# A depthwise convolution's taps on VectorE alone instead of on VectorE and GpSimd

**Trace summary.** How to read it: one execution, slowest core, us unless ns; L and a number is a source line. 1 busy time by engine, 2 the same in 40 slices (tenths; PEclk the granted TensorE clock), 3 DMA queues, 4 the chain that set the end, 5 groups by cost and what they waited for, 6 DMA issues and landing times.

```text
span 504.9 us, 9144 instructions; the slowest of 8 cores (500.4 to 504.9 us)
## 1 busy us (share of the span) xinstructions
PE 474.2 (94%) x3840; PEld 454.6 (90%) x3840; DVE 193.6 (38%) x561; ACT 132.9 (26%) x278; POOL 71.5 (14%) x122
## 2 busy tenths in 40 slices
PE   1769999999999999999999999988999999999995
PEld 1769999677898999999999999978998999999995
DVE  2553976677422423223223323533112332322322
ACT  2664532554251311111112412302003111111110
POOL 2443782000103910000000200000110000000000
PEclk9979999999999999999999999999999999999999
DMA  7957941322089999999999999998899599830002
GB/s 189 296 198 243 288 141 73 134 80 84 1 256 330 331 341 341 338 338 319 327 338 340 344 341 332 318 319 292 268 295 293 171 321 278 289 132 1 1 1 42
DMA packets 21432, 118.22 MB, mean 234 GB/s; under 512 B 2192, under 2 KB 6544, under 8 KB 8208
## 3 DMA queue, kind: packets, MB, share of 16 engines
q1 hardware_dynamic: 20672, 116.01, 70.9%
q10 hardware_dynamic: 720, 1.64, 1.0%
HBM read 117.10 MB, written 0.53 MB: 233 GB/s over the span
## 4 chain that ended last, share of the span: by engine, by line
PE 88%; DMA 4%; DVE 2%; ACT 2%; SPq 1%; issue 1%; DVEq 0%
PE ps L460 45%; PE ps L704 15%; PE ps L465 13%; PE ps L796 6%; DMA ring<-wstream 4%; PE ps L666 3%; PE ps L761 1%; PE ps L562 1%; PE ps L651 1%; PE ps L573 1%; PE ps L539 1%; SPq L337 1%; ACT L1001 1%; DVE tB L1312 0%; DVE hn L1199 0%
## 5 line engine op out<-in xcount | busy, mean ns | idle before, releaser
L460 PE MATMUL ps<-hn,ring 128*128 128x130 f32 (+1 forms) x1920 | 226.4, 276 | 1.5 <-issue 0.9
L460 PEld LDWEIGHTS ps<-hn,ring 128*128 128x128 f32 x1920 | 220.4, 191 | 2.4 <-issue 1.2
L704 PE MATMUL ps<-hid,ring 128*128 128x130 f32 x704 | 85.6, 275 | 1.5 <-DVE hid L1233 1.5
L704 PEld LDWEIGHTS ps<-hid,ring 128*128 128x128 f32 x704 | 81.9, 191 | 1.8 <-issue 1.8
L1005 ACT ACTIVATE tC<-tG,par 128x130 f32<-128x130 f32 x44 | 21.8, 495 | 148.6 <-DVE tG L1222 148.6
L1222 DVE TENSOR_TENSOR tG<-ps,rstdN 128x132 f32<-128x132 f32 (+1 forms) x44 | 12.9, 294 | 120.2 <-PE ps L460 115.6
L460 PE MATMUL ps<-hf,ring 128*128 128x162 f32 (+1 forms) x192 | 30.7, 325 | 17.2 <-DVE hf L1041 10.1
L460 PEld LDWEIGHTS ps<-hf,ring 128*128 128x128 f32 x192 | 29.4, 215 | 18.5 <-issue 10.1
L429 POOL TENSOR_TENSOR ssum<-ssum,sq 128x130 f32<-128x130 f32 (+1 forms) x21 | 9.7, 464 | 218.7 <-ACT sq L985 217.9
L1097 DVE SCALAR_TENSOR_TENSOR acc<-a,par,acc 128x132 f32<-128x132 f32 x100 | 30.6, 372 | 0.0
L796 PE MATMUL ps<-u,ring 128*128 128x130 f32 x256 | 28.8, 275 | 0.0
(11 more groups left out here) (168 smaller groups left out, 448.0 us busy)
## 6 DMA issues: line engine op xcount, KB each, us to landing
ring<-wstream SPq DMA_DIRECT2D x103, 1024.0 KB, 19.4
xr<-xw SPq DMA_DIRECT2D x2, 896.0 KB, 16.8
bm<-bias ACTq DMA_DIRECT2D x5, 320.0 KB, 2.9
xr<-xw SPq DMA_DIRECT2D x4, 320.0 KB, 8.4
ring<-wstream SPq DMA_DIRECT2D x2, 512.0 KB, 8.1
bm<-bias SPq DMA_DIRECT2D x3, 320.0 KB, 10.5
x<-xw SPq DMA_DIRECT2D x1, 528.0 KB, 14.6
wspr<-wsp SPq DMA_DIRECT2D x1, 512.0 KB, 3.9
```

Of the source, the lines that this page charges most:

```text
L460: mm = pe.matmul(out, weights(n, half, k), src[:, k, c0:c1], start=k == 0, stop=k == KB - 1)
L704: mm = pe.matmul(down_bank(m), weights(pair, b % 2, m), hid[:, b % 2, :], start=b == 0 and m % 3 == 0, stop=last)
```

**Starting point.**

- time, median of 3 runs: 507.08 us (506.51 to 507.85)
- profiled execution, its own time: 506.62 us
- its span, slowest core (all cores): 504.9 us (500.4 to 504.9)
- PE busy: 474.2 us, 94%
- VectorE busy: 193.6 us, 38%
- ScalarE busy: 132.9 us, 26%
- GpSimd busy: 71.5 us, 14%
- chain that ended last: PE 88%, DMA 4%, DVE 2%, ACT 2%

**Reference program.**

```python
z = h @ w_in
a_lin, a_gate, q, k, v = jnp.split(z, [...], axis=-1)
a = a_lin * jax.nn.sigmoid(a_gate)
a = causal_dwconv(a, conv_w, conv_b)      # y[t, c] = sum_k w[k, c] * x[t - 30 + k, c] + b[c]
a = jax.nn.silu(layer_norm(a, conv_ln_g, conv_ln_b))
o = chunked_rel_attention(q, k, v, qn_g, kn_g, rel_bias)
return jnp.concatenate([a, o], axis=-1) @ w_out
```

**Change tried.**

`POOL_TAPS` goes. VectorE takes all 30 taps after the first, 120 operations, into `acc`; the groups placed in its program before the last one keep their counts, and the last group takes what is left. The accumulator `accp`, the scratch `tp`, GpSimd's multiplies and adds and VectorE's four joining adds go too, and `conv_mean` waits for VectorE's last tap. GpSimd copies the halo queries as soon as they are normalized.

```diff
-POOL_TAPS = 5
-DVE_TAPS = CB * (TAPS - 1 - POOL_TAPS)
+DVE_TAPS = CB * (TAPS - 1)
...
-            pool.wait_ge(par_in, 16)
-            for n in range(CB * POOL_TAPS):
-                k, m = TAPS - POOL_TAPS + n // CB, n % CB
-                if n < CB:
-                    pool.wait_ge(glu, m + 1)
-                    pool.tensor_scalar(accp[:, m, :], a[:, m, k:k + MIX], col(C_CONVW + m * TAPS + k), None, ALU.mult).then_inc(cp_tap, 1)
-                else:
-                    pool.wait_ge(cp_tap, n)
-                    pool.tensor_scalar(tp[:], a[:, m, k:k + MIX], col(C_CONVW + m * TAPS + k), None, ALU.mult).then_inc(cp_mul, 1)
-                    pool.wait_ge(cp_mul, n - CB + 1)
-                    pool.tensor_tensor(accp[:, m, :], accp[:, m, :], tp[:], ALU.add).then_inc(cp_tap, 1)
-                if n == CB * POOL_TAPS // 2:
-                    pool.wait_ge(hq_zero, 1)
-                    pool.wait_ge(q_norm, 1)
-                    pool.wait_ge(cp_tap, n + 1)
...
+            pool.wait_ge(hq_zero, 1)
+            pool.wait_ge(q_norm, 1)
+            pool.wait_ge(n0_sum, 2 * (KB - 1))
...
             def conv_mean():
-                pe.wait_ge(cv_done, CB)
+                pe.wait_ge(cv_tap, DVE_TAPS)
                 pe.wait_ge(sc_max, NH)
...
             taps(DVE_TAPS)
-            for m in range(CB):
-                dve.wait_ge(cv_tap, DVE_TAPS - CB + m + 1)
-                dve.wait_ge(cp_tap, CB * (POOL_TAPS - 1) + m + 1)
-                dve.tensor_tensor(acc[:, m, :], acc[:, m, :], accp[:, m, :], ALU.add).then_inc(cv_done, 1)
             dve.wait_ge(ln_mean, 1)
```

More of the change, by code:

```diff
@@ L178, in program @@
         r_acc = r_a + 4 * CB * GLU
-        r_accp = r_acc + 4 * CB * MIX
-        r_ath = r_accp + 4 * CB * MIX
+        r_ath = r_acc + 4 * CB * MIX
         r_rstd = r_ath + 4 * NPAIR * MIX
@@ L195, in program @@
         acc = at("acc", r_acc, [P, CB, MIX])
-        accp = at("accp", r_accp, [P, CB, MIX])
         ath = at("ath", r_ath, [P, NPAIR, MIX])
@@ L199, in program @@
         tg = at("tg", r_ath + 672, [P, GLU])
-        tp = at("tp", r_ath + 1344, [P, MIX])
         rstdB = at("rstdB", r_rstd, [P, WIN])
@@ L261, in program @@
         lin_out, gate_out, sig, glu = sem("lin_out"), sem("gate_out"), sem("sig"), sem("glu")
-        cv_first, cv_tap, cp_mul, cp_tap, cv_done = sem("cv_first"), sem("cv_tap"), sem("cp_mul"), sem("cp_tap"), sem("cv_done")
+        cv_first, cv_tap = sem("cv_first"), sem("cv_tap")
         q_raw, q_sq, q_sum, q_ln, q_exp, q_norm = sem("q_raw"), sem("q_sq"), sem("q_sum"), sem("q_ln"), sem("q_exp"), sem("q_norm")
@@ L390, in _ @@
                     pool.tensor_tensor(ssum0[:, c], ssum0[:, c], sqx[:, m % 2, 0:w], ALU.add).then_inc(n0_sum, 1)
-            pool.wait_ge(par_in, 16)
-            for n in range(CB * POOL_TAPS):
-                k, m = TAPS - POOL_TAPS + n // CB, n % CB
-                if n < CB:
-                    pool.wait_ge(glu, m + 1)
-                    pool.tensor_scalar(accp[:, m, :], a[:, m, k:k + MIX], col(C_CONVW + m * TAPS + k), None, ALU.mult).then_inc(cp_tap, 1)
-                else:
-                    pool.wait_ge(cp_tap, n)
-                    pool.tensor_scalar(tp[:], a[:, m, k:k + MIX], col(C_CONVW + m * TAPS + k), None, ALU.mult).then_inc(cp_mul, 1)
-                    pool.wait_ge(cp_mul, n - CB + 1)
-                    pool.tensor_tensor(accp[:, m, :], accp[:, m, :], tp[:], ALU.add).then_inc(cp_tap, 1)
-                if n == CB * POOL_TAPS // 2:
-                    pool.wait_ge(hq_zero, 1)
-                    pool.wait_ge(q_norm, 1)
-                    pool.wait_ge(cp_tap, n + 1)
[L409 to L414, removed]
+            pool.wait_ge(hq_zero, 1)
+            pool.wait_ge(q_norm, 1)
+            pool.wait_ge(n0_sum, 2 * (KB - 1))
+            for r in range(2):
+                rows = slice(HD * r, HD * r + HD)
+                for j, c in ((0, 0), (2, MIX - 2)):
+                    mm = pool.tensor_copy(hq[rows, :, 4 * r + j:4 * r + j + 2], Q[rows, :, c:c + 2])
+            mm.then_inc(hq_in, 1)
+            pool.wait_ge(hq_in, 1)
             pool.wait_ge(h_copy, 1)
```

**Effect.** Slower: a run takes 0.92% more time than it did.

The kernel with the change takes 512.38 us (median of 4 executions), against 507.47 us for the kernel before, measured beside it (4 executions). The ratio is 1.0092, with a 95% interval of 1.0061 to 1.0123, so the change makes the kernel slower by 3.1 to 6.2 us, 4.7 us at the ratio itself. The ratios in this document leave out disturbed executions, here one of the changed kernel of 529.57 us, in which cores 2 and 3 had a mean granted clock of 0.94 against 0.99 on the others; its other three took 511.34 to 513.12 us.

The account below looks back on a forecast made before the run. The prediction took PE to bound the kernel around 130 us, with VectorE just off the chain. PE's standstill before the mean gave 507.1 + 3.8 = 510.9 us, range 509.8 to 513.6 us.

Parts of the forecast that it names:

- The slack is about 1 us: Before the convolution's mean: VectorE's work ended at 131.83 us, PE took up the mean at 132.84 us; twenty taps overrun this.
- Nothing gives the time back: Behind the mean: everything is PE's chain or hangs on it, and next weights wait for slots, so the 3.8 us stay.
- The new gap: PE's predicted standstill of about 3.8 us before the convolution's mean, while VectorE finishes its last group of 32 taps.
- the early one: PE's idle stretch between about 24.5 and 29.6 us in the kernel before, where the granted clock fell to 0.50.
- the risk itself: Behind the new gap: clock falls in the slowest core, adding about 3 us, for 514 us; one chance in five.
- The way to end not slower: At VectorE's last group: without GpSimd's taps it starts about 4 us earlier, hiding the extra taps, for 507.2 us.

**Why the prediction was right, and where a step of it missed.**

The main cause: the change lengthens VectorE's last group of taps from 12 to 32 operations, and TensorE's matmuls for the convolution's mean, which wait for the last of them, come 3.6 to 3.7 us later than before, counted from each core's first value matmul. A kernel with the same change but with the last group back at 12 operations, because the five extra taps per block were left out, took 1.0001 times the time before (0.9977 to 1.0026). One with all 120 taps, twenty of them moved into VectorE's idle time, took 0.9997 times (0.9982 to 1.0013). So neither the work on VectorE nor anything else in the change costs anything that could be measured, only where its end lies. A second part follows from the first: the wait of 3.5 us brought TensorE's granted clock to 0.50, and the matmuls behind it took 1.6 to 2.9 us longer, depending on the core.

- "The slack is about 1 us; a tap more costs 0.27 us, twenty 5.4 us; the four adds go, -0.9 us; TensorE stands for 3.8 us." This held. The group of 32 took 8.62 us where 3.28 + 5.4 = 8.7 us was expected, the wait in the trace is 3.5 us on the slowest core, and the mean comes 3.7 us late. Twelve operations more instead of twenty gave a wait of 1.4 us, as the same sum says, and a ratio of 1.0021 (1.0007 to 1.0035), which the 1.5 us of that sum fit.
- "Nothing gives the time back." This held. From the output projection on, the slowest core needed 361.2 us before and 361.9 us after, and the eight cores 359.7 to 361.7 us before and 359.7 to 361.9 us after.
- "The new gap is shorter than the early one; if it too brings the clock down in the slowest core, some 6 us of matmuls at half speed would add about 3 us; one chance in five." This step missed, in its chance above all. The granted clock fell to 0.50 on all eight cores. It stayed there for 3.4 us on six of them, which added 1.6 to 1.8 us, and for 6.8 us on cores 4 and 6, which added 2.9 us. So the size of 3 us was right for two cores and too large for the other six, the slowest among them. With 1.7 us the sum would have been 507.1 + 3.7 + 1.7 = 512.5 us, beside the 512.38 us measured; the single executions spread too far (511.3 to 513.1 us) for so close an agreement to mean much.
- The chance came from one core of the kernel before, core 3, where TensorE had stood for 5.0 us early in the program. The other cores of the same trace stood for less at the same place, 3.6 us (core 4), 3.8 us (core 1) and 4.0 us (core 0), and the clock fell on all eight. The timeline of TensorE on core 4, with the wait in brackets, and a window of 2 us behind it, with the granted clock as third number from the end:

```profile
26.41 7.87 PE L460 MATMUL ps<-hf,ring 128*128 128x162 f32 x43 [3.60 <-DMA ring<-wstream]
28.00:30.00 2.00, 2.00 (x9) 2.00 (x9) 1.90 (x4) 1.50 (x5) 1.60 (x2) 0.50 0.81 287
```

A wait shorter than the 3.8 us that was forecast had thus already brought the clock to 0.50. The size was to be read there too: it stayed low for 3.4 us on cores 0, 1 and 4 and for 6.8 us on the other five.

- The range, 509.8 to 513.6 us, held the time with some luck. It ended below the 514 us that the risk itself was said to bring. It held because the slowest core, which in the profiled execution started the stage 2 to 3 us later than cores 4 and 6, was one of those with the short stretch at half clock; with 2.9 us the sum is 513.7 us.
- The way to end not slower, that GpSimd's taps had slowed VectorE and would let it reach its last group 4 us earlier, had something true in it that did not count. GpSimd's taps did slow VectorE, but the time came out as longer waits (between 54 and 80 us VectorE stood 4.2 us instead of 2.4 us for the key matmuls): the last group begins 39.1 us after the first value matmul in both kernels (127.72 - 88.6 us, 127.96 - 88.9 us), as ScalarE's exponential sets that moment.

That the slow matmuls are the work of the idle time was shown with 14 matmuls of no use put into the wait. TensorE then stood only 0.4 us, the clock stayed at 1.00 on all eight cores, and the stage was 1.5 to 2.8 us shorter than with the change alone, although the mean came at the same moment. The ratio was 1.0066 (1.0045 to 1.0087). The clock's rows agree with the Trainium skill: "TensorE: Matmul & The Clock Gate", section "What's actually happening", says that the array's clock is held back by default and released by activity, and its states are 1.2 and 2.4 GHz; here the granted clock was 0.50 or 1.00 except in the windows in which it changed, it came back while TensorE was at work, and matmuls of 512 columns started every 0.43 us or every 0.23 us.

What stays open is what decides whether the clock falls behind a wait longer than 1.4 us. The length of the wait alone does not. Early in the program TensorE waits for weights on every core, and in the traces of the experiments the clock fell after such waits of 2.04 us and 2.90 us and stayed at 1.00 after others of 2.77 us, 2.97 us and even 3.73 us. The matmuls bear this out: in the window from 28 to 30 us there were 17 behind the wait of 3.73 us and 9 behind that of 2.90 us. No run here tells why, nor why the same wait of 3.5 us held the clock down for 3.4 us on six cores and for 6.8 us on two.

**What to carry to other kernels.**

Work moved to an engine that is idle more than half of its time is free only if it goes where the engine is idle. Look for the wait in which the bound engine takes the result, compute the end of the group in front of it from the cost of one more operation in a row, and place the new operations in earlier waits of that engine; here 20 operations cost 4.7 us at the end of the group and nothing in the gaps. A new wait of TensorE of two microseconds or more has a second term: the matmuls behind it may run at half clock. The chance and the price of that are read from earlier stretches of the same trace in which TensorE stood still, and on all cores, not on the slowest alone, as one wait cost 1.6 us on one core and 2.9 us on another.

**What the runs showed of the hardware that was not expected.**

- A single wait of 3.5 us brought TensorE's granted clock to 0.50 on each of 8 cores, at a cost of 1.6 to 2.9 us for the 26 matmuls behind it. A wait of 1.4 us on each of 8 cores, and one of 0.4 us on each of 8, left it at 1.00. For longer waits the length alone did not settle it: a wait of 2.04 us was followed by 0.50, one of 3.73 us was not. Nor did it set how long the clock stayed down: 3.4 us on six cores and 6.8 us on two behind the wait of 3.5 us.
- GpSimd's taps made VectorE's slower. Between 50 and 80 us the windows are nearly alike in VectorE's operations (57 and 56), with and without them, first before, then after:

```profile
50.00:80.00 30.00, 29.64 (x169) 28.39 (x168) 24.76 (x57) 11.76 (x17) 24.24 (x36) 1.00 0.70 216
```

```profile
50.00:80.00 30.00, 29.64 (x168) 28.40 (x168) 21.63 (x56) 11.90 (x17) 1.82 (x4) 1.00 0.65 217
```

VectorE is busy 24.76 us beside 24.24 us of GpSimd's work, and 21.63 us beside 1.82 us. The kernel with five taps left out, in which GpSimd has none either, does its 57 operations in 22.00 us. The groups of instructions in about the same stretch (54 to 80 us), with busy time and mean ns of one, name the taps as what shrinks most, before and then after:

```profile
L1097 DVE SCALAR_TENSOR_TENSOR acc<-a,par,acc 128x132 f32<-128x132 f32 x40 | 13.7, 406 | 0.0
```

```profile
L1080 DVE SCALAR_TENSOR_TENSOR acc<-a,par,acc 128x132 f32<-128x132 f32 x39 | 11.0, 347 | 0.0
```

One tap takes 406 ns on average beside GpSimd and 347 ns alone. The median is 347 ns in both, so some of the taps carry the difference; the longest took 612 ns beside GpSimd and 352 ns alone. Over the whole span the 100 taps were busy for 30.6 us in the kernel before and for 28.2 us in the one with five taps left out. That is a large part of why VectorE's busy time grew by only 1 us with twenty taps more. The Trainium skill, "GPSIMD Engine Reference", section "Specifications", says that GpSimd shares its SBUF interfaces with VectorE and that they contend with VectorE's instructions that have two SBUF inputs; the taps have two, and the trace agrees. It cost nothing here, as VectorE was waiting for others anyway.
